# A 31-tap convolution on one core: eight taps go to GpSimd as additions of ScalarE's products, VectorE sums in PSUM

## The edit

Taps 2 to 9 are taken from TensorE and VectorE in every group. ScalarE makes tap 2 as the start of `cv_acc`, and taps 3 to 9 as seven products in a ring of four buffers `cv_pr` (`tap_products`); GpSimd adds the products into `cv_acc` with seven `tensor_tensor` (`pool_adds`). An addition waits for its product and for the addition before it. A product waits until the addition four earlier has been done.

VectorE's two running sums move to PSUM banks 5, 6 and 7, by turns (`sum_bank`). ScalarE begins one (tap 0 with the bias), VectorE the other with a `tensor_scalar` (tap 1), and 21 taps follow on VectorE (19 in the last group). `join` waits for all seven additions and adds `cv_acc` and the two sums with two operations. `cv_a` gets 32 columns of zeros in front, so taps begun by ScalarE are full 512 columns wide.

TensorE has no diagonal matmuls in groups 0 to 6; in the last group tile "d" has two taps (10 and 11) in place of eight. `cv_dg`, `cv_yh` and `cv_yl` for groups 0 to 6, the transfers for `cv_yl` there and the split of the tap weights go. The channel sum is made by GpSimd `tensor_tensor` in place of transfers. Gates 0 to 5 are copied raw into `cv_G`; SiLU runs on four of them in one operation (2048 columns) at the end of group 6, and on two (1024 columns) in the last group. The mean is now summed in bank 4, after `gate_out` has reached 8.

```diff
+POOL_TAPS = tuple(range(2, 10))
+POOL_ADDS = len(POOL_TAPS) - 1
+PRODUCT_RING = 4
+RAW_GATES = KC - 2
...
+        def sum_bank(c, n):
+            return ps[:, 5 + (2 * c + 2 + n) % 3, :]
...
+            def pool_adds(c, a, b):
+                acc = cv_acc[:, c % 2, :]
+                for n in range(POOL_ADDS * c + a, POOL_ADDS * c + b):
+                    pool.wait_ge(taps_begun, 2 * c + 2)
+                    pool.wait_ge(tap_product, n + 1)
+                    if n:
+                        pool.wait_ge(pool_summed, n)
+                    pool.tensor_tensor(acc, acc, cv_pr[:, n % PRODUCT_RING, :], ALU.add).then_inc(pool_summed, 1)
...
+            def tap_products(c, a, b):
+                for j in range(a, b):
+                    n = POOL_ADDS * c + j
+                    if n >= PRODUCT_RING:
+                        act.wait_ge(pool_summed, n + 1 - PRODUCT_RING)
+                    act.activation(cv_pr[:, n % PRODUCT_RING, :], shifted(c, POOL_TAPS[1 + j]), ACT.Copy,
+                                   scale=tap_col(c, POOL_TAPS[1 + j])).then_inc(tap_product, 1)
...
-                act.activation(cv_G[:, c, :], ps[:, 4, :], ACT.Silu).then_inc(gate_out, 1)
+                act.activation(cv_G[:, c, :], ps[:, 4, :], ACT.Silu if c >= RAW_GATES else ACT.Copy).then_inc(gate_out, 1)
                 k.up(gate_out)
+                if c == RAW_GATES:
+                    act.wait_ge(gate_out, RAW_GATES)
+                    act.activation(cv_G[:, 0:4, :], cv_G[:, 0:4, :], ACT.Silu)
             prep()
+            act.activation(cv_G[:, 4:RAW_GATES, :], cv_G[:, 4:RAW_GATES, :], ACT.Silu)
             prep()
...
+            def join(c):
+                total = tmp[:, c % 2, :]
                 dve.wait_ge(dve_chain, k.at(dve_chain))
+                dve.wait_ge(pool_summed, POOL_ADDS * (c + 1))
+                link(dve.tensor_tensor(total, sum_bank(c, 0), cv_acc[:, c % 2, :], ALU.add))
                 if c < KC - 1:
+                    dve.tensor_tensor(cv_Y[:, c, :], sum_bank(c, 1), total, ALU.add).then_inc(y_done, 1)
```

More of the change, by code:

```diff
@@ L88 @@
 TURN = (6.28125, 0.0019350051879882812, 3.019916e-07)
-NEAR_TAPS = 3
 PLE_AT = (2, 3, 4, 5)
-PE_TAPS = [tuple(range(2, 2 + NEAR_TAPS))] * (KC - 1) + [tuple(range(2, 2 + KC))]
-DVE_TAPS = [tuple(t for t in range(CONV_W) if t not in taps) for taps in PE_TAPS]
+POOL_TAPS = tuple(range(2, 10))
+POOL_ADDS = len(POOL_TAPS) - 1
+PRODUCT_RING = 4
+RAW_GATES = KC - 2
+LAST_TAPS = tuple(range(10, 12))
+DVE_TAPS = [tuple(t for t in range(CONV_W) if t not in POOL_TAPS and (c < KC - 1 or t not in LAST_TAPS))
+            for c in range(KC)]
 CONV_ORDER = [("a", 0), ("s", 0)] + [e for c in range(KC) for e in
@@ L504, in quarters, with shifted, tap_col @@
             return t[:, QUARTER * first:QUARTER * (first + n)]
[L506 to L516, removed]
+        def sum_bank(c, n):
+            return ps[:, 5 + (2 * c + 2 + n) % 3, :]
+        def shifted(c, t):
+            return cv_a[:, c % 2, PAD - t:PAD - t + S]
+        def tap_col(c, t):
+            return col("taps", 32 * c + CONV_W - 1 - t)
         @block.sync
@@ L575, in _ @@
             for c in range(KC):
-                y_low(c)
-                for n in range(3 if c < KC - 1 else 2):
-                    low(RING + 3 * c + n)
+                if c == KC - 1:
+                    y_low()
+                    channel_sum(c - 1)
+                low(RING + 3 * c)
+                pool_adds(c, 0, 2)
+                low(RING + 3 * c + 1)
+                pool_adds(c, 2, 4)
+                if c < KC - 1:
+                    low(RING + 3 * c + 2)
+                pool_adds(c, 4, POOL_ADDS)
                 if c in PLE_AT:
                     ple_low(PLE_AT.index(c))
-                if c:
+                if 1 < c < KC - 1:
                     channel_sum(c - 1)
@@ L893, in conv_gate @@
                 k.up(gated)
[L895 to L902, removed]
             act.preload_act_table_set("sigmoid_and_others")
@@ L909, in _ @@
                     act.wait_ge(y_done, c - 1)
[L910 to L918, removed]
+                act.activation(sum_bank(c, 0), shifted(c, 0), ACT.Identity, bias=col("taps", 32 * c + CONV_W),
+                               scale=tap_col(c, 0)).then_inc(taps_begun, 1)
+                act.activation(cv_acc[:, c % 2, :], shifted(c, POOL_TAPS[0]), ACT.Copy,
+                               scale=tap_col(c, POOL_TAPS[0])).then_inc(taps_begun, 1)
+                if c == KC - 1:
+                    copy(cv_yh[:, PAD:PAD + S], shifted(c, 0))
+                    act.activation(cv_yl[:, PAD:PAD + S].bitcast(F32R), shifted(c, 0), ACT.Copy, scale=-1.0)\
+                        .then_inc(y_hi, 1)
                 prep()
-                if c < KC - 1:
-                    make_diag(c)
+                tap_products(c, 0, 2)
                 prep()
+                tap_products(c, 2, 4)
                 if c < KC - 1:
@@ L1661, in _ @@
                 dve.wait_ge(gated, k.up(gated))
[L1662 to L1665, removed]
+                dve.tensor_tensor(shifted(c, 0), ps[:, 2 * (c % 2), :], cv_sg[:, c % 2, :], ALU.mult)\
+                    .then_inc(read_out, 1)
                 dve.wait_ge(read_out, k.up(read_out))
-                k.up(y_hi)
                 if c:
[L1669 to L1677, removed]
+                    join(c - 1)
+                first, second, *others = DVE_TAPS[c]
+                dve.tensor_scalar(sum_bank(c, 1), shifted(c, second), tap_col(c, second), None, ALU.mult)\
+                    .then_inc(dve_chain, 1)
+                k.up(dve_chain)
+                for n, t in enumerate(others):
+                    acc = sum_bank(c, n % 2)[:, t:S]
+                    if n == 0:
+                        dve.wait_ge(taps_begun, 2 * c + 1)
+                    else:
                         dve.wait_ge(dve_chain, k.at(dve_chain, -1))
-                    dve.scalar_tensor_tensor(acc, a[:, 0:S - t], w, acc, ALU.mult, ALU.add).then_inc(dve_chain, 1)
+                    dve.scalar_tensor_tensor(acc, cv_a[:, c % 2, PAD:PAD + S - t], tap_col(c, t), acc, ALU.mult, ALU.add)\
+                        .then_inc(dve_chain, 1)
                     k.up(dve_chain)
-            add_sums(KC - 1)
-            add_diag(KC - 1)
+            join(KC - 1)
             for _ in range(RING + 3 * KC - 1 - k.n["prep"]):
@@ L2364, in _ @@
                     project(0, 0, READ0[0] + KC)
[L2365 to L2373, removed]
+                    pe.wait_ge(y_done, c)
+                    pe.wait_ge(y_lo, 16)
+                    tile([(5, True, True, [(n, cv_yh[:, PAD - t:PAD - t + S], cv_yl.bitcast(F32R)[:, PAD - t:PAD - t + S])
+                                           for n, t in enumerate(LAST_TAPS)])])
                 k.up(read_out)
             k.up(gate_out, KC)
-            for s_ in (y_hi, y_done):
-                k.up(s_, KC)
+            k.up(y_done, KC)
             stage_end(pe, "pe", k, 0)
@@ L2892, in _arrays @@
             diag = np.zeros((1, P, KC, P), f)
-            for n, tap in enumerate(PE_TAPS[c]):
+            for n, tap in enumerate(LAST_TAPS):
                 diag[0, np.arange(P), n, np.arange(P)] = conv_dw[0][CONV_W - 1 - tap, P * c:P * (c + 1)]
```

66 lines of the change are left out of this document (26 added, 40 removed).

## The program it belongs to

```python
y = a * jax.nn.sigmoid(b)
y = lax.conv_general_dilated(
    y, dw[:, None, :].astype(y.dtype), window_strides=(1,),
    padding=((CONV_WIDTH - 1, 0),), dimension_numbers=('NWC', 'WIO', 'NWC'),
    feature_group_count=CONV_DIM) + dw_b
y = layer_norm(y, ln_g, ln_b)
y = jax.nn.silu(y) * jax.nn.silu(gate)
return y @ w_out
```

## Where the time went without the edit

| | |
|---|---|
| median of 3 runs | 1782.96 us (1782.12 to 1783.45) |
| the profiled execution's own time | 1783.8 us |
| its span in the trace | 1781.4 us |
| PE busy | 1759.5 us, 99% of the span |
| ScalarE busy | 1167.9 us, 66% |
| VectorE busy | 1138.1 us, 64% |
| GpSimd busy | 315.3 us, 18% |
| granted TensorE clock, mean | 0.999 of full |
| convolution, first to last VectorE instruction | 33.35 to 185.05 us |

### Profiler output for the unedited kernel

One profiled execution on the slowest core, in us unless ns is written; L12 is line 12 of the kernel. 1 busy time (PEld: TensorE's weight loads), 2 busy tenths in 40 slices (PEclk: granted clock), 3 DMA queues, 4 the chain that ended last, 5 costly groups with the idle time before them and its releaser, 6 DMA issues.

```text
span 1781.4 us, 26641 instructions
## 1 busy us (share of the span) xinstructions
PE 1759.5 (99%) x10285; PEld 1456.3 (82%) x10285; DVE 1138.1 (64%) x1946; ACT 1167.9 (66%) x1730; POOL 315.3 (18%) x409
## 2 busy tenths in 40 slices
PE   8999999999999999999999999999999999999999
PEld 6788678777787887989989876767777879899897
DVE  6999668756647677727537465696754477275372
ACT  6677768667667676746647675666675567466473
POOL 1122111322322111111111111001110111111111
PEclk9999999999999999999999999999999999999999
DMA  8798698765665687787787976545656887878777
GB/s 247 184 213 204 173 236 205 170 159 133 157 153 134 158 202 183 185 188 185 194 188 178 257 191 155 119 112 131 148 130 165 204 190 182 202 173 192 193 174 182
DMA packets 93644, 317.54 MB, mean 178 GB/s; under 512 B 12368, under 2 KB 12496, under 8 KB 92752
## 3 DMA queue, kind: packets, MB, share of 16 engines
q0 software_dynamic: 47440, 148.93, 44.2%
q1 hardware_dynamic: 43488, 156.00, 27.5%
q10 hardware_dynamic: 2592, 10.94, 1.7%
HBM read 160.88 MB, written 6.29 MB: 94 GB/s over the span
## 4 chain that ended last, share of the span: by engine, by line
PE 77%; DVE 13%; ACT 5%; DMA 3%; issue 2%; ACTq 0%; DVEq 0%
PE ps L2133 45%; PE ps L2243 18%; DVE cv_acc L1679 3%; DVE tmp L1679 3%; PE ps L2150 3%; DMA w_lo<-w_raw 2%; PE ps L2208 2%; ACT w_hi L615 1%; PE ps L2471 1%; PE ps L2483 1%; ACT w_lo L629 1%; PE ps L2726 1%; PE ps L2687 1%; PE ps L2512 1%; PE ps L2771 1%
## 5 line engine op out<-in xcount | busy, mean ns | idle before, releaser
L550 POOL DMA_DIRECT2D w_lo<-w_raw x289 | 249.9, 865 | 1346.0 <-ACT w_lo L629 1265.4
L615 ACT ACTIVATE w_hi<-w_raw 128x1024 fp32r<-128x1024 f32 (+1 forms) x289 | 288.6, 999 | 139.7 <-PE ps L2133 122.6
L2133 PE MATMUL ps<-H_hi,w_hi 128*128 128x512 f32 x680 | 278.4, 409 | 4.7 <-DMA w_lo<-w_raw 4.7
L2133 PE MATMUL ps<-H_hi,w_lo 128*128 128x512 f32 x680 | 265.7, 391 | 0.0
L2133 PE MATMUL ps<-H_lo,w_hi 128*128 128x512 f32 x680 | 265.6, 391 | 0.0
L629 ACT ACTIVATE w_lo<-w_raw 128x1024 fp32r<-128x1024 f32 x253 | 264.8, 1047 | 0.0
L2133 PEld LDWEIGHTS ps<-H_hi,w_hi 128*128 128x128 f32 x680 | 128.0, 188 | 40.4 <-issue 9.5
L1365 DVE SCALAR_TENSOR_TENSOR X<-ps,X 128x512 f32<-128x512 f32 (+1 forms) x68 | 49.2, 723 | 174.1 <-PE ps L2133 166.2
L2133 PEld LDWEIGHTS ps<-H_lo,w_hi 128*128 128x128 f32 x680 | 128.2, 188 | 32.0 <-issue 6.5
L2133 PEld LDWEIGHTS ps<-H_hi,w_lo 128*128 128x128 f32 x680 | 128.0, 188 | 27.3
L2133 PE MATMUL ps<-mid_hi,w_hi 128*128 128x512 f32 x352 | 137.2, 390 | 1.5 <-DVE mid_lo L1372 1.5
(11 more groups left out here) (426 smaller groups left out, 4061.7 us busy)
## 6 DMA issues: line engine op xcount, KB each, us to landing
w_raw<-weights SPq DMA_DIRECT2D x289, 512.0 KB, 4.3
w_lo<-w_raw POOLq DMA_DIRECT2D x253, 512.0 KB, 5.3
w_lo<-w_raw POOLq DMA_DIRECT2D x36, 256.0 KB, 4.7
cv_yl<-cv_a POOLq DMA_DIRECT2D x8, 256.0 KB, 3.3
pl_P<-spill ACTq DMA_DIRECT2D x1, 2048.0 KB, 9.7
spill<-X ACTq DMA_DIRECT2D x8, 256.0 KB, 6.7
X<-spill ACTq DMA_DIRECT2D x2, 1024.0 KB, 6.4
out<-X SPq DMA_DIRECT2D x8, 256.0 KB, 3.8
```

The costliest lines, as they stand in the source:

```text
L550: pool.dma_start(w_lo[:, u, 0:width], w_raw[:, u, 0:width], accum_op=ALU.add).then_inc(lo_landed[u], 16)
L615: return act.activation(out_ap, in_ap, ACT.Copy)
L2133: mm = pe.matmul(ps[:, bank, :], w, x, start=first and n == 0 and q == 0, stop=last and n == len(blocks) - 1 and q == 2, skip_group_check= ...
```

## A guess before measuring

VectorE's pace set the 19.0 us group, with TensorE almost without slack at 18.4. First square at 175.6 instead of 187.50, plus 1.6 us of clock, gave -10.3 us: 1783.8 to 1773.5 profiled, 1772.7 median; range 1765 to 1780.

## Measured

The kernel now needs 0.51% less time.

The changed kernel takes 1774.02 us (median of 4 runs, 1773.18 to 1776.79), the kernel before 1783.2 on the same chip (4 runs, 1782.12 to 1786.58). The ratio is 0.9949, with a 95% interval of 0.9934 to 0.9964: faster by 0.5%. The forecast was 1772.7 us with a range of 1765 to 1780. So the time was right, and so was the lead at the end of the convolution.

A forecast was written before the change was run, and what follows sets the result against it.

The forecast's parts named there:

- VectorE's group: VectorE in the convolution: 2.26 + 0.65 + 21 taps of 0.645 us make 16.5 us a group.
- The first group: Start of the convolution: `low` issued at 37.7, landing in 6.2 us, so g(0) runs from 43.9 to 49.4.
- g(6): End of the convolution's loop: 51.5 + 1.6 + 6 x 16.32 + 1.0 puts its end at 152.0.
- a hole: GpSimd, before its first addition: a gap expected in the trace as a sign of the forecast.
- The loop: Convolution groups: no shorter than TensorE's 16.3 us, at most 2.7 us gained a group, 16 us over six.
- Late weights: g's weights landing late in the six groups: 1 us put for all, with up to 6 us.
- The tail: Last group to first square: ScalarE last, 21.0 us, square at 175.6; 1.6 us of half clock on sums of squares.
- The sum: Whole change: 175.6 + 1.6 - 187.5 = -10.3 us.
- What follows is unchanged and moves with it: Behind the sums of squares: later stages keep their length, so the whole -10.3 us reaches the end.
- The cheap start: Rival on the first group: no TensorE idleness ahead of a(2); with a slightly shorter tap, 1765 us.
- The dear tap: VectorE's tap in PSUM, bounded from above by 0.73 us; would take most of the gain, to 1780 us.
- GpSimd as the pace setter: Rival in the loop: group of 8a + 2.2 us, decisive from an addition of 1.9 us on; slower; chance 0.08.

The follow-up runs named there:

- the cut additions: GpSimd's additions cut to 64 of 512 columns, against the changed kernel; 1774.87 us in one run.
- the second set: The changed kernel unaltered, run again beside the others on this chip; 1776.97 us, ratio 0.9954 to the kernel before.

## Looking back

### Why the prediction was right, and where it wasn't

- **VectorE's group: right.** A tap in PSUM was put at 0.645 us and takes 0.638; the sum of 16.5 us was 0.4 too dear (16.06 without the wait), the group is TensorE's 16.32 us wherever nobody waits, and that was the forecast's pace. The reason given, that a row with a PSUM input was no dearer, was enough.
- **The first group: wrong, 4.0 us too dear.** The sum for g(6) has a(2) begin at 51.5 and charges 1.6 us of clock behind it. No run shows a delay ahead of GpSimd's first addition, which the 51.5 contains and which was to show as a hole; it was the author's estimate. The first addition stands 0.64 us behind the issue, the one behind the next issue 0.61, and the cut additions bound the share of what stands ahead of it at 0.07 us. `low` for a(2) goes out at 41.53. The copy of g(0) at 49.09 is as forecast (49.4) in the first trace, and a(2) starts then, 2.4 us ahead of the 51.5. The 1.6 us are what the clock cost behind the wait for g(0) before, 8 x (0.42 - 0.23); here no clock is lost, 1.00 from 34 to 49.
- **The loop: mis-sized.** Late weights were put at 1 us with up to 6; the changed kernel shows 4.0, 3.0 and 1.7 us over 97.9 in its three traces. An addition was put at 1.2 and takes 1.30, 1.47 with its wait, and 1.6 behind an issue; the joins waited for it, as said. What was missing is the spread of landings: two medians (5.4 and 7.1 us) stood for a span of 4.4 to 9.1 over all traces, and a `low` that goes out 4.1 to 5.8 us into a group that needs it at 10.9 is late each time a landing is slow.
- **g(6)** was due at 152.0: it came at 150.99, 152.58 and 149.34. In the first trace the two errors, 4.0 too dear and 3.0 too cheap, nearly cancelled. That is luck.
- **The tail: right in kind, a little small.** From the last group to the first square 21.7 us in place of 21.0; 0.78 of it is ScalarE's wait for a free product buffer, held by GpSimd's addition. The sums of squares lost 2.24 us where 1.6 were charged, the loss of the earlier trace rows once more.
- **The sum** for r, -10.3 us, came out at 195.92 - 185.63 = 10.3, by errors that cancelled; the other traces of the changed kernel have 8.6 and 12.5.
- **"What follows is unchanged and moves with it": wrong** by 3.4 to 6.2 us, above. The traced execution took 1776.79 us where the sum gave 1773.5 for it. Its own median lies nearer, 1.3 us above the forecast, and that of the second set 4.3 above, both inside the range. That the first is so near is luck in part.
- **The rivals.** The cheap start that the range names, with no idleness of TensorE ahead of a(2), was the true state of the first group in the first trace, with the loop's and the tail's losses on top. The dear tap fell to the 0.638. GpSimd as the pace setter fell to its 1.3 us; but the run with sums in SBUF shows how near a real one was: the same additions make VectorE the bound at up to 25.8 us a group where both of VectorE's inputs come from SBUF.

### What to carry to other kernels

Ask of work that moves to GpSimd not only what it costs there but what it does to VectorE: in this kernel, with two SBUF inputs on VectorE, one tap passed for each addition, at 1.84 us, and with one of the inputs in PSUM a tap took 0.64 beside the same additions. Where a schedule leaves TensorE idle for some us ahead of dense work, look at the clock behind the pause (here pauses of 5.58 and 1.55 us, and 9.94 us of matmuls in place of 7.70), and fill the pause with small matmuls before tuning anything finer. And size a prefetch by the slow landings of its queue, not by the median (here up to 9.1 us against medians of 5.4 and 7.1); a single trace of a loop that depends on them proves little, so take two or three before a loop gain of a few us is believed.

### What the hardware showed that was not expected

- The instruction that the program's text doesn't contain, ahead of GpSimd's first addition (`ISA` in the list, two MODIFY_POOL_CONFIG of 0.34 us in the trace): no delay that can be seen (0.64 against 0.60 us for an addition of 64 columns).
- An addition on GpSimd of 512 columns takes 1.30 us, of 64 columns 0.32; directly behind a transfer's issue each takes 0.3 more.
- A tap that reads and writes the same PSUM bank was no dearer on VectorE than one from and to SBUF, 0.638 against 0.645 us apart.
- Two SBUF inputs on VectorE beside additions on GpSimd: 1.84 us a tap in place of 0.64, and 1.50 in place of 1.30 us an addition.
- One kind of transfer, 512 KB issued by GpSimd, lands after 4.4 to 9.1 us in the same loop, over its traces.
